# Turning attention outputs with DMA transposes instead of identity matmuls in a two-layer decoder trunk

**Trace summary.** One profiled execution on the slowest core, in us unless ns is written; L12 is line 12 of the kernel. 1 busy time (PEld: TensorE's weight loads), 2 busy tenths in 40 slices (PEclk: granted clock), 3 DMA queues, 4 the chain that ended last, 5 costly groups with the idle time before them and its releaser, 6 DMA issues.

```text
span 2120.7 us, 38237 instructions; the slowest of 8 cores (2113.2 to 2120.7 us)
## 1 busy us (share of the span) xinstructions
PE 2024.4 (95%) x12692; PEld 1026.1 (48%) x12692; DVE 1046.7 (49%) x1728; ACT 827.2 (39%) x1488; POOL 763.5 (36%) x684
## 2 busy tenths in 40 slices
PE   5899999999999999999988999999999999999997
PEld 2456665444444444444445666644444444444443
DVE  5735585334445443334586546743443534443347
ACT  4477855424223111111436786552242311111124
POOL 3514463423422333333245435434242333333321
PEclk9899999999999999999999999999999999999999
DMA  8111115634431222222232111274443122222214
GB/s 222 31 32 17 18 20 157 131 63 82 78 75 38 40 41 40 40 40 40 95 98 37 26 18 31 69 183 85 75 75 64 36 40 41 41 40 41 40 23 157
DMA packets 21740, 133.62 MB, mean 63 GB/s; under 512 B 2480, under 2 KB 4656, under 8 KB 14320
## 3 DMA queue, kind: packets, MB, share of 16 engines
q0 software_dynamic: 12816, 85.99, 23.0%
q1 hardware_dynamic: 8736, 45.19, 6.2%
HBM read 200.37 MB, written 16.78 MB: 102 GB/s over the span
## 4 chain that ended last, share of the span: by engine, by line
PE 83%; DVE 8%; issue 5%; ACT 2%; DMA 1%; POOL 1%; DVEq 0%; SPq 0%; POOLq 0%; ACTq 0%
PE ps L1144 21%; PE ps L1153 20%; PE ps L1115 15%; PE ps L1135 5%; PE ps L1126 4%; PE ps L987 4%; PE ps L1055 4%; PE ps L1012 3%; PE ps L1093 2%; PE ps L962 1%; DVE tmpA L1259 1%; PE ps L998 1%; DVE hT L1242 1%; DVE xT_sb L1270 1%; DMA xT_sb<-xT 1%
## 5 line engine op out<-in xcount | busy, mean ns | idle before, releaser
L1347 DVE TENSOR_TENSOR xT_sb<-ps,xT_sb 128x512 f32<-128x512 f32 (+1 forms) x584 | 398.0, 683 | 538.4 <-PE ps L1153 411.8
L1414 POOL TENSOR_TENSOR oT<-oT 128x512 bf16<-128x512 bf16 x256 | 273.8, 1070 | 629.6 <-ACT oT L1229 629.5
L1153 PE MATMUL ps<-oT,wr 128*128 128x512 bf16 (+1 forms) x2080 | 467.1, 378 | 10.3 <-DVE xT_sb L1347 6.3
L1144 PE MATMUL ps<-hT,wr 128*128 128x512 bf16 x2048 | 454.4, 379 | 1.3 <-DVE hT L1242 1.3
L1229 ACT ACTIVATE oT<-ps 128x512 bf16<-128x512 f32 x256 | 152.8, 597 | 646.7 <-PE ps L1144 643.5
L1210 ACT ACTIVATE xT_sb<-ps 128x512 bf16<-128x512 f32 (+1 forms) x624 | 326.7, 547 | 184.5 <-PE ps L1047 47.2
L1115 PE MATMUL ps<-hT,wr 128*128 128x512 bf16 x1536 | 363.1, 379 | 0.5 <-ACT xT_sb L1189 0.4
L1153 PEld LDWEIGHTS ps<-oT,wr 128*128 128x128 bf16 x2080 | 203.3, 98 | 254.5 <-issue 22.6
L1144 PEld LDWEIGHTS ps<-hT,wr 128*128 128x128 bf16 x2048 | 200.4, 98 | 243.1 <-issue 2.2
L1115 PEld LDWEIGHTS ps<-hT,wr 128*128 128x128 bf16 x1536 | 149.7, 98 | 180.4 <-issue 2.9
L987 PE MATMUL ps<-hT,wr 128*128 128x512 bf16 x768 | 219.0, 392 | 12.8 <-DVE tmpA L1259 5.1
(11 more groups left out here) (110 smaller groups left out, 1986.5 us busy)
## 6 DMA issues: line engine op xcount, KB each, us to landing
wr<-wstream POOLq DMA_DIRECT2D x42, 1024.0 KB, 8.4
wr<-wstream POOLq DMA_DIRECT2D x32, 960.0 KB, 8.0
wr<-wstream POOLq DMA_DIRECT2D x11, 768.0 KB, 7.1
xT_sb<-xT SPq DMA_DIRECT2D x16, 512.0 KB, 19.7
xT_sb<-xT SPq DMA_DIRECT2D x4, 2048.0 KB, 13.4
xspill<-xT_sb SPq DMA_DIRECT2D x4, 2048.0 KB, 7.0
xT_sb<-xspill SPq DMA_DIRECT2D x4, 2048.0 KB, 12.4
outT<-xT_sb SPq DMA_DIRECT2D x12, 512.0 KB, 2.8
```

The lines of the kernel that those rows point to most:

```text
L1144: m = e.matmul(banks[s["bank"]][:, :], lhsT=wU[:, kc, s["j"] * 128:(s["j"] + 1) * 128], rhs=hT[:, kc, s["tt"] * 512:(s["tt"] + 1) * 512], ...
L1153: m = e.matmul(banks[s["bank"]][:, 0:s["n"]], lhsT=wD[:, jj, s["co"] * 128:(s["co"] + 1) * 128], rhs=uT[s["ui"]][:, jj, s["off"]:s["off"] ...
L1347: e.tensor_tensor(out=dst, in0=banks[s["bank"]][:, 0:n], in1=dst, op=ALU.add).then_inc(sem["x"], C.up("x", i))
L1414: e.tensor_tensor(out=uT[s["ui"]][:, s["j"], :], in0=r, in1=r, op=ALU.mult).then_inc(sem["u"], C.up("u", i))
```

**Old kernel.**

- median of 3 runs: 2123.39 us (2122.53 to 2124.9)
- the profiled execution, its own time: 2122.23 us
- its span on the slowest core (5): 2120.7 us
- spans of the 8 cores: 2113.2 to 2120.7 us
- granted TensorE clock, mean of each core: 0.989 to 0.992

**Computes.**

```python
def hybrid_layer(x, mem, pos, g_mix, w_in, w_pa, w_pb, w_pm, w_o, g_mem, w_mkv, g_mlp, w_up, w_down):
    h = rms_norm(x, g_mix)
    z = h @ w_in
    ...
    gates = jax.nn.sigmoid(z[..., o3:].reshape(B, S, N_BRANCH, D_MODEL))
    o_a = dilated_mixer(partial_rope(qkv_a[:, :, 0], pos) * scale,
                        partial_rope(qkv_a[:, :, 1], pos), qkv_a[:, :, 2])
    o_b = moba_attn(partial_rope(qkv_b[:, :, 0], pos) * scale,
                    partial_rope(qkv_b[:, :, 1], pos), qkv_b[:, :, 2]).reshape(B, S, WIDTH_B)
    o_m = memory_attn(q_m * scale, rms_norm(mem, g_mem), w_mkv)
    y = (gates[:, :, 0] * (o_a @ w_pa) + gates[:, :, 1] * (o_b @ w_pb)
         + gates[:, :, 2] * (o_m @ w_pm))
    x = x + y @ w_o
    hm = rms_norm(x, g_mlp)
    x = x + jnp.square(jax.nn.relu(hm @ w_up)) @ w_down
    return x
```

**Patch.** The turn is no longer four matmuls against the identity into a PSUM bank of the score ring and a copy by ScalarE into `oT`. It is one `dma_start_transpose` on the SP queue from `ob` to `oT`, with one semaphore for each of the four buffers. A turn takes no PSUM bank any more. The projections in the mix wait for the last turn of each of the four buffers, and a buffer is free again when its transpose has landed.

```diff
-        fin = ("ocp", last["turn"][1])
+        fin = sum(turned.values(), ())
...
     def turn(f):
-        b, bfree = bank["S"].take()
-        s = add("turn", bank=b, bfree=bfree, **f)
-        left["ob"][f["ob"]] = (("turn", s["id"]),)
-        bank_left[b] = (("ocp", s["id"]),)
+        s = add("turn", **f)
+        left["ob"][f["ob"]] = turned[f["ob"]] = (("turned%d" % f["ob"], s["id"]),)
...
-                elif k == "turn":
-                    w.wait_ge("fin", s["fin"])
-                    w.all_of(s["bfree"])
-                    for j in range(4):
-                        m = e.matmul(banks[s["bank"]][:, j * 128:(j + 1) * 128], lhsT=obuf[s["ob"]][:, j, :], rhs=ident, start=True, stop=True)
-                    m.then_inc(sem["turn"], C.up("turn", i))
...
-                    w.wait_ge(*s["fin"])
+                    w.all_of(s["fin"])
...
-                elif k == "turn":
-                    w.wait_ge("turn", i)
-                    e.activation(out=oT[:, s["chunk"], s["tok0"]:s["tok0"] + 512], in_=banks[s["bank"]][:, :], func=AF.Copy).then_inc(sem["ocp"], C.up("ocp", i))
...
+                elif k == "turn":
+                    name = "turned%d" % s["ob"]
+                    w.wait_ge("fin", s["fin"])
+                    e.dma_start_transpose(out=oT[:, s["chunk"], s["tok0"]:s["tok0"] + 512].rearrange("p (j t) -> p j t", j=4),
+                                          in_=obuf[s["ob"]][:].rearrange("p j d -> p (j d)")).then_inc(sem[name], C.up(name, i, 16))
```

More of the change, by code:

```diff
@@ L150 @@
     matmul = activation = tensor_tensor = tensor_scalar = scalar_tensor_tensor = wait_ge
-    tensor_copy = memset = dma_start = tensor_reduce = max = then_inc = reciprocal = stream_shuffle = wait_ge
+    tensor_copy = memset = dma_start = tensor_reduce = max = then_inc = reciprocal = stream_shuffle = dma_start_transpose = wait_ge
 class Waits:
@@ L490, in plan @@
     turns = deque()
-    obs = {}
+    obs, turned = {}, {}
     tick = [0]
@@ L726, in plan @@
                     pr = add("mixp", l=l, half=half, c=c, t2=t2, i=i, wi=wi, bank=b, bfree=bfree, rn=rn, ti=ti, sg=s["id"],
-                             fin=fin if i > 0 else afin[half * 2 + t2])
+                             fin=fin if i > 0 else (afin[half * 2 + t2],))
                     bank_left[b] = (("prod", pr["id"]),)
@@ L860, in plan @@
     return steps
-PE_SEMS = ("stat", "mk", "mv", "qk", "v", "score", "pv", "route", "bt", "qm", "gate", "mixp", "wo", "up", "down", "turn")
-ACT_SEMS = ("warm", "sqr", "ln", "rstd", "mk0", "mvt", "vt", "exp", "aln", "aexp", "qa", "qmc", "sig", "relu", "ocp")
+PE_SEMS = ("stat", "mk", "mv", "qk", "v", "score", "pv", "route", "bt", "qm", "gate", "mixp", "wo", "up", "down")
+ACT_SEMS = ("warm", "sqr", "ln", "rstd", "mk0", "mvt", "vt", "exp", "aln", "aexp", "qa", "qmc", "sig", "relu")
 DVE_SEMS = ( "h", "mk1", "shuf", "cosm", "qk1", "acc", "fin", "afin", "kmr", "kmb", "gsb", "top", "pick", "prod", "x", "outmul", "frec")
 POOL_SEMS = ("eps", "ropefill", "own0", "own", "ones0", "kmb0", "kmz", "vmones", "bt0", "vones", "sinm", "qk0", "y1", "y", "u")
-DMA_SEMS = ("w0v", "cb", "gcol", "memload", "rope", "stored", "aug_set0", "aug_set1", "augz1", "augz2")
+DMA_SEMS = ("w0v", "cb", "gcol", "memload", "rope", "stored", "aug_set0", "aug_set1", "augz1", "augz2", "turned0", "turned1", "turned2", "turned3")
 def build_nc():
```

**Effect.** New time over old: 0.9971, so close to no change.

The changed kernel takes 2117.02 us (median of 6 runs) against 2122.55 us before: 5.5 us less, a ratio of 0.9971 with a 95% interval of 0.996 to 0.9983. In a second set of runs it came out at 0.998 (0.9969 to 0.9991). Both are faster, by about half of the 12 us of the forecast or less.

A forecast was written before the change was run, and what follows sets the result against it. The prediction took TensorE to bound the kernel: minus 15.5 us for the matmuls, about 4 us taken back, 1 us added for shorter ScalarE waits, about minus 12 us in all. It predicted 2111 us, range 2103 to 2127 us.

The forecast's parts named there:

- TensorE bounds the kernel there, and the turns are on its path: Two attention phases: TensorE, 94 to 98% busy, is the one path through them, so removing the turns' matmuls shortens the kernel.
- The 160 matmuls fill 15.5 us of TensorE: Turns in both attention phases: 160 matmuls, pipelined, fill 15.5 us of TensorE; nothing replaces them there, so minus 15.5 us.
- About 4 us are taken back, where the next wait is for VectorE: Attention phases: where TensorE's next wait is for VectorE, it just waits longer; about 4 us of the gain lost.
- ScalarE's 23.7 us only free banks sooner, for 1 us: Attention phases: 40 evictions, 23.7 us of ScalarE, vanish; banks free sooner for the scores, shorter ScalarE waits counted as 1 us.
- The transposes can only hurt through their latency: SP queue, attention phases: transfers land in 2.3 to 9.9 us; four buffers would hide some 40 us of latency.
- The rival, over 14 us for a transpose with writes of two bytes: Attention phases: slow transposes stall VectorE, then TensorE, about 1 us a turn; about 2150 us; chance of any slower result 0.13.

**Why the forecast had the direction and not the size.**

**Main cause.** The forecast was 12 us faster, 2111 us, with a range of 2103 to 2127 us. The change made the kernel 5.5 us faster (2117.02 for 2122.55 us, ratio 0.9971, 0.996 to 0.9983), and the gain comes from the turns of the block heads: with these 24 alone turned by DMA (out of 40; a turn brings an attention output into the layout that the projections read) the kernel was 6.8 us faster (ratio 0.9968), with the 16 of the memory heads alone it was no faster (1.0005, 0.9992 to 1.0017). In the stretches with block units (the attention of the block-sparse heads), 20 turns in two layers, the time between fixed marks in the traces (the same exponentials of ScalarE in each kernel) fell by 6.35 us. Three things were taken away there, and kernels with one after the other taken away split the sum:

```
block units of both layers, us, least of 8 cores              sum   step
kernel before                                              342.27
ScalarE's copies gone, matmuls and score banks kept        340.36  -1.9
matmuls gone too, scores in the banks of before            339.1   -1.3
no place in the order of the score banks either (change)   335.92  -3.2
```

(339.1 is an estimate, good to 0.2 us: it has 1.5 us taken off, because every core had 3.4 us or more at the lower clock in layer 2. In layer 1 each of the four kernels had a core at the full clock, and there the steps are 0.9, 0.6 and 1.8 us. The kernels of the second and third row ran in later sets, on two chips; the changed kernel itself, run twice, took 171.05 and 171.04 us in layer 1.) The largest part is the score bank, which the forecast had only as something that the copies free sooner. The split holds for this order of taking away; no run gives back the bank while the matmuls stay.

That the time fell inside the forecast's range is in part luck: the matmuls were priced at 15.5 us and brought some 2 us, and the place in the ring of banks, at 3.2 us, made up for a part of it without having been a term of the sum.

**"TensorE bounds the kernel there, and the turns are on its path."** This held in direction, and for about half of the time. When the four matmuls of each turn were run twice the kernel became 4.9 us slower (1.0023), with nothing else changed, for 8.9 us of added work. The busy share was also read too high: in the stretches of 100 us that hold the turns it was 89, 96 and 95% in layer 1 and 85, 98 and 95% in layer 2, not 94 to 98%.

**"The 160 matmuls fill 15.5 us of TensorE."** This is the step that failed in size. 15.5 us is the busy time of 40 groups, each drawn 0.39 us long. The next group starts 0.23 us after a turn's first matmul, and starts within it are 55 to 56 ns apart, so TensorE gives 222 ns to a turn and 8.9 us to all. Doubling the matmuls added 9.0 us of busy time and 4.9 us of kernel time, where 0.39 us a turn would have made 15. The Trainium skill, Perfetto Trace Analysis, section "Identifying the Most-Contended Engine", says that matmul busy share is not a good measure of how close a kernel is to the roofline, because pipelined instructions look smaller in the trace. The measurement agrees that busy time misleads and differs in the direction: these short groups look larger, by 15.5/8.9 = 1.7.

**"About 4 us are taken back, where the next wait is for VectorE."** The mechanism was right, one of its places can now be named, and the size was too small. In the units of the dilated heads, where the memory heads are placed, VectorE paces the stage: with the turns gone TensorE waited 1.44 us instead of 0.90 us for the write that frees the output bank, and these waits were 2.3 us instead of 1.4 us in a layer's stage. With 9 turns in it, 9 x 0.222 = 2.0 us, each stage became only 0.38 us shorter, so 1.6 us a layer are given back, 3.2 us together. In the block units 20 turns are 4.4 us of TensorE, and with the score banks kept in their old order only 1.3 us of it came out. So some 6 of the 8.4 us were given back, where the forecast had 4 of 15.5. Which waits took the part in the block units is open.

**"ScalarE's 23.7 us only free banks sooner, for 1 us."** Nearly right for the copies alone: with the copies gone and the matmuls kept the kernel was 1.3 us faster (0.9994, 0.998 to 1.0007), 1.9 us in the block units and 0.7 us slower in the units with the memory heads. The term missed that a turn itself took one of three score banks, so the next score had to do with two. Single turns show it. At the turn of the 136th exponential in layer 1 both kernels without matmuls came 0.40 us ahead; with the scores in their old banks 0.24 us were given back at the very next exponential, in the changed kernel nothing. At the 56th in layer 2 the changed kernel came 0.48 us ahead and kept 0.37 us; the one with the old banks came 0.14 us ahead and kept nothing.

**Nothing was said of the banks of the second layer.** 20 turns fewer in layer 1 put the scores of layer 2 into other banks, and its first score then waited 8.0 us for VectorE to release one, not 4.7 us. With the old order kept that wait was 4.7 us again and the stretch around it 52.59 us in place of 54.11 us. Ten profiled runs agree: the stretch took 52.6 to 53.0 us in the five in which layer 1 used as many places of the ring of three banks as before or a multiple of three fewer, and 53.8 to 54.4 us in the other five. With the longer wait the lower clock lasted longer too (10.2 us or more on each core in place of 6.8 us or more), so the wait and the clock share this cost; how they share it is open. So the bank order gave 3.2 us in the block units and took up to 1.5 us back here; in all, the kernel with the old order was 1.5 us slower than the changed one (0.9987 beside 0.998, intervals that overlap). This also says why the kernel with the block heads alone by DMA did at least as well as the full change: it kept the short first wait.

**"The transposes can only hurt through their latency", and it would be hidden.** The latency was hidden: 2.4 us from issue to landing, and no wait for a buffer. It lies where the Trainium skill, DMA: Bandwidth & Descriptors, section "Anatomy of one DMA — SWDGE (gpsimd) path", has a fixed cost of about 2.0 us for a DMA of another issue path; for 131 KB its formula makes an estimate of 2.3 us. The rival, over 14 us for a transpose with writes of two bytes, did not come: the packets of a transpose were of 256 bytes (512 of them, and 32 of 4 bytes). That they can hurt in no other way was not shown. Four transposes for each one made the kernel 4.7 us slower than the changed one (1.0002 beside 0.998), 0.04 us for each extra, part of it in waits for buffers that only that kernel has. The rival that their traffic eats the missing 6.5 us would have made it 10 us or more. So the 40 transposes of the change cost little, 1.6 us by proportion of that, an estimate.

**The sum, by the marks:** -6.35 us in the block units, -0.76 us in the units with memory heads, +1.33 us at the start of layer 2, together -5.8 us; the times say -5.5 and, in the second set of runs, -4.2 us. What is left open: a part of each difference comes from a few microseconds at the lower clock that fall differently in each run (mean 42.3 us a core before, 43.9 us after), so the small terms are known to a few tenths at best, and the timed total to about 2 us.

**What to carry to other kernels.**

Price short matmuls by the distance between their starts, not by their busy time: the group's drawn end overlaps its successor. When a helper step gives up a place in a ring of PSUM banks, count the bank as a cost of its own, here more than the matmuls in it; and a change in the number of takes rotates all later banks, so look at the first waits of the next stage. Where another engine paces a stage (TensorE waits there for the same release before and after), work taken from TensorE is given back at the next such wait.

**What the runs showed of the hardware that was not expected.**

- A DMA transpose of 128 x 512 bf16 from SBUF to SBUF took SP 1.18 us to issue and landed 2.4 us after its issue, in 512 packets of 256 bytes and 32 of 4 bytes. Its least time was the same 2.4 us; the most was 9.5 us.
- The transposes did not slow the engines' instructions beside them: VectorE's writes into ob took 425 ns before and after, and ScalarE's exponentials 547 and 546 ns in the mean.
